# Idle TensorE products around the RMS norms, the column sums of the norm reordered, and the key latent's root and scaling moved by one unit

## The edit

`Squares.sums` issues the column sums of the running sum for all position tiles first, and then waits for the last square and issues its column sums. `root` issues products of the ones tile with the identity, whose result nobody reads, on TensorE: six ahead of the sums, three behind them (ahead of the wait for the reciprocal) and eight behind the spreading products. They write the accumulator bank of the next linear layer's second unit, whose first product clears it. In `in_proj` the key latent's root and reciprocal move from behind unit 3 to behind unit 2, and its scaling from behind unit 4 to behind unit 3.

```diff
--- before.py
+++ after.py
@@ -549,11 +549,12 @@
             pe.wait_ge(*token)
         pe.wait_ge(*self.added.at(self.nk - 2))
         for t in range(self.n // P):
-            out = c.bank(7, 1, NC + t)
-            pe.matmul(out, c.RS[:, t * P:(t + 1) * P], c.ONES[:, 0:1], start=True, stop=False)
-            if t == 0:
-                pe.wait_ge(*self.squared.at(self.nk))
-            mm = pe.matmul(out, self.place(self.nk - 1)[:, t * P:(t + 1) * P], c.ONES[:, 0:1], start=False, stop=True)
+            pe.matmul(c.bank(7, 1, NC + t), c.RS[:, t * P:(t + 1) * P], c.ONES[:, 0:1], start=(t == 0), stop=False,
+                      skip_group_check=True)
+        pe.wait_ge(*self.squared.at(self.nk))
+        for t in range(self.n // P):
+            mm = pe.matmul(c.bank(7, 1, NC + t), self.place(self.nk - 1)[:, t * P:(t + 1) * P], c.ONES[:, 0:1], start=False,
+                           stop=True, skip_group_check=True)
         mm.then_inc(*self.summed.up())
         return self.summed.at(1)
 
@@ -631,7 +632,16 @@
 
     @block.tensor
     def _(pe):
+        b = banks_of(c.pos + 1, n, 3)[0]
+        for token in c.bank_free.get(b, ()):
+            pe.wait_ge(*token)
+
+        def idle_products(count):
+            for _ in range(count):
+                pe.matmul(c.bank(b, P), c.ONES[:], c.ID[:], start=True, stop=True)
+        idle_products(6)
         summed.append(squares.sums(pe))
+        idle_products(3)
         for token in c.bank_free.get(6, ()):
             pe.wait_ge(*token)
         pe.wait_ge(*rec.at(1))
@@ -639,6 +649,7 @@
             out = c.bank(6, P, t * P) if t < 4 else c.bank(7, P, (t - 4) * P)
             mm = pe.matmul(out, c.RC[:, 8 + t:9 + t].broadcast_to([P, P]), c.ID[:], start=True, stop=True)
         mm.then_inc(*spread.up())
+        idle_products(8)
         c.bank_free[6] = [over]
         c.bank_free[7] = [over] if nt > 4 else [sqrt.at(1)]
 
@@ -1045,20 +1056,20 @@
     def scalar2(act, j):
         if j == 0:
             knorm.square(act, 0, done.at(1))
-        if j == 3:
-            knorm.root(act)
         if 2 <= j <= 4:
             qnorm.square(act, j - 2, done.at(j + 1), (None, knorm.added, qnorm.added)[j - 2] and
                          (None, knorm.added, qnorm.added)[j - 2].at(1))
+        if j == 2:
+            knorm.root(act)
         if j == 5:
             qnorm.root(act)
             if sets:
                 sets[0].copy(act)
 
     def vector2(dve, j):
+        if j == 2:
+            knorm.invert(dve)
         if j == 3:
-            knorm.invert(dve)
-        if j == 4:
             knorm.apply(dve)
         if j == 5:
             qnorm.invert(dve)
```

## What the kernel has to compute

```python
def rms_norm(x, g):
    y = x * lax.rsqrt(jnp.mean(x * x, axis=-1, keepdims=True) + NORM_EPS)
    return y * g

# first block, each of 2 layers (x: 512 x 1024, ctx: 256 x 1024)
h  = modulate(rms_norm(x, g_mix[l]), sh1, sc1)
f_in, c_q, c_kv, k_rope_raw = split_in_proj(h @ w_in[l])     # widths 256, 384, 128, 32
kv = rms_norm(c_kv, g_kv) @ w_kv_b                           # key latent
q  = rms_norm(c_q, g_q) @ w_q_b                              # query latent
x = x + gt1 * (concat(fourier_mix, attention) @ w_out[l])
x = x + gt2 * conv_ffn(modulate(rms_norm(x, g_ffn[l]), sh2, sc2))
# (ctx goes the same way in layer 0); then x = rms_norm(x, g_final)

# second block, each of 2 layers
mix = mixer(rmsnorm(h, gains[0]))       # gated delta rule and mLSTM, or windowed attention
h = h + rmsnorm(mix, gains[1])
hn = rmsnorm(h, gains[2])
ff = square(relu(hn @ w_up[layer])) @ w_down[layer]
h = h + rmsnorm(ff, gains[3])
h = h + sigmoid(h @ w_ple_gate[layer]) * (p[layer] @ w_ple[layer])
```

## The kernel as it stood

| | before |
|---|---|
| median of 3 runs | 3435.2 us (3422.32 to 3440.33) |
| profiled execution, its own time | 3431.05 us |
| span of the profile | 3428.9 us |
| TensorE busy (PE) | 3220.2 us, 94% |
| VectorE busy (DVE) | 1548.0 us, 45% |
| ScalarE busy (ACT) | 1166.6 us, 34% |
| mean granted TensorE clock | 0.963 |
| chain that ended last, share on PE | 83% |

### Its profile

How to read it: one execution, slowest core, us unless ns; L and a number is a source line. 1 busy time by engine, 2 the same in 40 slices (tenths; PEclk the granted TensorE clock), 3 DMA queues, 4 the chain that set the end, 5 groups by cost and what they waited for, 6 DMA issues and landing times.

```text
span 3428.9 us, 42192 instructions
## 1 busy us (share of the span) xinstructions
PE 3220.2 (94%) x17354; PEld 2536.4 (74%) x17354; DVE 1548.0 (45%) x2331; ACT 1166.6 (34%) x1892; POOL 166.5 (5%) x222
## 2 busy tenths in 40 slices
PE   7898899999999899999999999999999888899998
PEld 5655577887888656678887777877888676688886
DVE  2144535425445345464545444235334456453444
ACT  3134433313223234442434442234222335432232
POOL 0012200000000012100000010000000004100000
PEclk9899999999999899999998999889999999999999
DMA  6500013333212110122232101112223121132231
GB/s 242 208 26 1 1 50 129 118 117 141 68 57 75 65 55 1 37 81 92 95 103 71 62 32 44 38 62 99 87 97 98 56 84 38 68 99 97 94 98 56
DMA packets 74029, 269.26 MB, mean 79 GB/s; under 512 B 9064, under 2 KB 9832, under 8 KB 72560
## 3 DMA queue, kind: packets, MB, share of 16 engines
q1 hardware_dynamic: 73840, 266.57, 22.7%
HBM read 264.44 MB, written 2.10 MB: 78 GB/s over the span
## 4 chain that ended last, share of the span: by engine, by line
PE 83%; DVE 7%; issue 4%; ACT 3%; DMA 1%; POOL 1%; SPq 0%; ACTq 0%; DVEq 0%; POOLq 0%
PE PS L393 63%; PE PS L1285 2%; PE PS L1262 2%; PE PS L1188 2%; PE PS L480 2%; DVE room L1468 1%; PE PS L1272 1%; PE PS L585 1%; PE PS L1242 1%; POOL room L2584 1%; DMA RING<-in_stream 1%; PE PS L640 1%; DMA room<-in_w_ada 1%; PE PS L2910 1%; DVE H L2804 1%
## 5 line engine op out<-in xcount | busy, mean ns | idle before, releaser
L393 PE MATMUL PS<-room,WHI 128*128 128x512 f32 (+1 forms) x7200 | 2044.9, 381 | 58.3 <-DVE room L715 13.8
L393 PEld LDWEIGHTS PS<-room,WHI 128*128 128x128 f32 x7200 | 1272.7, 191 | 350.9 <-issue 91.8
L393 PE MATMUL PS<-room,WLO 128*128 128x512 f32 (+1 forms) x3600 | 1247.3, 376 | 0.0
L393 PEld LDWEIGHTS PS<-room,WLO 128*128 128x128 f32 x3600 | 641.0, 191 | 127.2
L349 DVE TENSOR_TENSOR WLO<-RING,WHI 128x1024 fp32r<-128x1024 f32 x371 | 455.0, 1227 | 374.4 <-ACT WHI L340 373.2
L340 ACT ACTIVATE WHI<-RING 128x1024 fp32r<-128x1024 f32 x371 | 390.1, 1054 | 544.5 <-PE PS L393 534.6
L831 DVE SCALAR_TENSOR_TENSOR H<-PS,VEC,H 128x511 f32<-128x511 f32 (+1 forms) x132 | 83.1, 657 | 309.0 <-ACT H L809 309.0
L809 ACT ACTIVATE H<-PS,VEC 128x512 f32<-128x512 f32 (+1 forms) x132 | 88.4, 704 | 350.5 <-PE PS L393 350.5
L1262 PE MATMUL PS<-room 96*128 96x256 f32 (+1 forms) x432 | 154.3, 476 | 11.2 <-ACT SQ L1373 7.7
L774 DVE SCALAR_TENSOR_TENSOR X<-PS,MOD,X 128x512 f32<-128x512 f32 x96 | 60.5, 658 | 221.6 <-PE PS L393 221.5
L1468 DVE TENSOR_REDUCE room<-PS 128x1 f32<-128x768 f32 (+1 forms) x120 | 101.9, 849 | 100.8 <-PE PS L1262 100.3
(11 more groups left out here) (354 smaller groups left out, 2667.4 us busy)
## 6 DMA issues: line engine op xcount, KB each, us to landing
RING<-in_stream SPq DMA_DIRECT2D x370, 512.0 KB, 3.5
room<-in_w_ada SPq DMA_DIRECT2D x84, 512.0 KB, 5.6
H<-in_w_ada SPq DMA_DIRECT2D x12, 512.0 KB, 4.5
room<-in_consts SPq DMA_DIRECT2D x4, 1024.0 KB, 9.7
room<-in_wq SPq DMA_DIRECT2D x2, 1728.0 KB, 6.9
X<-in_x_in SPq DMA_DIRECT2D x2, 1536.0 KB, 9.5
room<-in_wple SPq DMA_DIRECT2D x2, 1024.0 KB, 5.0
out_dram<-H SPq DMA_DIRECT2D x8, 256.0 KB, 2.0
```

The lines of the kernel that those rows point to most:

```text
L393: mm = pe.matmul(acc, wt[:, w], xt[:, k * xw + lo:k * xw + lo + q], start=(k == 0 and z == 0), stop=(k == kt - 1 and z == 2))
```

## Timing with the edit

Run time went down by 1.2%.

| | before | after |
|---|---|---|
| median | 3435.3 us (3422.32 to 3440.33, 4 runs) | 3388.9 us (3386.09 to 3392.42, 4 runs) |
| profiled execution, its own time | 3431.05 us | 3392.42 us |
| span of the profile | 3428.9 us | 3390.3 us |
| TensorE busy | 3220.2 us | 3228.5 us |
| mean granted clock | 0.963 | 0.977 |

The ratio is 0.9884 (95% interval 0.9855 to 0.9913): faster by 1.2%, or 40 us, give or take 10; the medians are 46 us apart and the two profiled executions 39 us. TensorE's busy time rose by 8 us although 187 idle products were added (11 norms with 17 each); the mean granted clock is higher, so other products ran less often at half clock.

The account below looks back on a forecast made before the run. TensorE, busy 94% of the span and carrying the chain of waits, was taken to bound the kernel. Norms 20, projection waits 16 and clock behind them 6 sum to 42 us, so 3435 becomes 3393 us, range 3373 to 3414.

Parts of the forecast that it names:

- The new order of the column sums: Norms: issuing the running sum's columns first was taken to be worth some 0.1 us each.
- The waits in the projections, 16 us: Input projections: key latent's scaling (9.2 us) and root (6.9 us) one unit sooner are ready when TensorE arrives, saving 16 us.
- The clock behind those waits, 6 us: Input projections: each wait is followed by a half-clock stretch, as at 132 us; another 6 us of these counted as saved.
- Norms, 20 us: All 11 norms: idle products keep the clock up, 1.8 us saved a norm, 20 us in all.
- The estimate of a norm where TensorE sets the pace, 3 us: Read near 2692 us: products keeping the clock up save 1.0 us on the spreading and 2 us on the restart.
- The forecast that VectorE would absorb the restart where a norm feeds an up-projection: After the two norms feeding an up-projection VectorE sets the pace, so a faster restart is absorbed; no separate size given.
- The first norm: First norm: may even pay for the idle products instead of gaining; no size given.
- The late squares: Norms with late squares: may even pay for the idle products; no size given.
- The strongest way to the other side: Clock falls despite products: they overrun by 2 us a norm (22 us), eat the projections' 16 us; 3441 us; slower 0.02.

## Review

### Why the prediction was right, and which terms were mis-sized

The prediction was 3393 us (3373 to 3414), faster; measured were 3388.9 us and a ratio of 0.9884. The main cause of the gain is the key latent's norm moved one unit sooner in the two input projections: with that part alone the kernel took 3399.7 us beside 3427.0 us of the kernel before (0.9916, interval 0.9902 to 0.9930). The idle products alone gave 3408.2 us (0.9940, 0.9925 to 0.9954). The product of the two ratios, 0.9857, lies just inside the interval of the whole (0.9855 to 0.9913), so the parts together explain all of the gain and, if anything, more. The new order of the column sums was not tried alone; a gain from it is not seen, as the wait for the running sum is 3.7 us in the whole change and 3.6 us with the idle products and the old order.

That the median came within 4 us of the forecast is in part luck: the clock behind the projections' waits was put too low and the norms, by what the traces place there, too high, and the two misses cancel.

**The waits in the projections, 16 us: right.** TensorE's waits for the key latent's root (6.9 us) and scaling (9.2 us) are gone in the profile after, and no other wait took their place in the projections.

**The clock behind those waits, 6 us: too small by half.** The projections gained 27.0 us between the two traces (14.9 and 12.1), and 29.0 us with this part alone (17.0 and 12.0), so the clock returned 11 to 13 us. The kernel before shows the price: its first wait was followed by 0.50 at 108 to 112 us, its second by 0.50 from 128 to 136 us. With the waits kept in time and filled with idle products the kernel still gained 9 us (0.9972, 0.9956 to 0.9987), which the clock explains. The prediction looked at one row at half clock and guessed; each of the four waits had some 3 to 10 us at 0.50 around and behind it (worked out from the granted clock of windows of 4 us), and products that run there take twice their time. The Trainium skill, "TensorE: Matmul & The Clock Gate", in the section on what is actually happening, says that "the default state is throttled, and activity releases the throttle"; by that sentence a wait is paid twice, and the trace agrees with its 0.50 behind the waits and 1.00 before them. It is not the whole account of this case: with the waits gone the clock still fell to 0.57 (120 to 124 us) behind 2.7 us of one-column sums, with TensorE busy all the time. So the 11 to 13 us are what was left after such falls.

**Norms, 20 us: inside what the idle products gave when timed alone, but twice what the traces place there.** Timed alone the products gave 16 to 26 us; on top of the projections' part they gave some 11 us. The traces place about 10 us at the eleven norms, 0.9 us each and not 1.8. Of the rest, 7 us arose in the recurrences, whose clock differs between executions; whether the products have any part in that is open.

- The estimate of a norm where TensorE sets the pace, 3 us, fits the third and fourth norm, which gave 2.7 and 3.1 us.
- The second norm gave 2.5 us and lost them in the same layer. TensorE came to a product that needs a transfer of `w_ada`, waited 4.01 us for it instead of 1.92, and then ran at 0.50. Without the eight products behind the spreading it went on at the same time, 534.18 instead of 534.20 us. The prediction has no term for a transfer that sets the pace.
- At the very norm that the estimate was read from, near 2692 us, it failed. The layer did start warm (0.71 us for its first two products instead of 1.19, idle time 0.98 us instead of 4.06). But what comes behind it is a gated embedding, where TensorE stops at a product that waits for ScalarE, and ScalarE is behind eight tiles that VectorE hands over at 1.86 us each. TensorE got there sooner and waited 3.1 us instead of 1.2, then ran at 0.50 in the middle of the layer. Together with the column sums and the spreading this norm lost 1.1 us. Without the eight products behind the spreading TensorE waited 0.2 us there and the norm gained 0.9 us. The last norm lost 1.5 us, but by a fall of the clock that a kernel without products in its norms has at the same place.
- The forecast that VectorE would absorb the restart where a norm feeds an up-projection held: after the seventh norm the saving was 41.26 us when VectorE scaled the first tile and 41.26 us 60 us later, so the warm start added nothing.
- The first norm came out even: nine products stand ahead of its spreading and made VectorE's first scaling 2.0 us later, and the warmer layer gave these 2 us back. The kernel was 1.1 us late there, but had been so since 16 us of the span, when its first transfer landed later. The late squares did not pay; the fifth and sixth norm, around them, gave 5.7 us together.

**The strongest way to the other side** (the clock falls in spite of the products) occurred in places. At the second, third, sixth and ninth norm the spreading still ran at 0.50 for most or all of its time (208 to 231 ns from one instruction to the next, against 122 at 1.00), and at the norm near 2692 us the clock fell in the middle of it, so that the eight products behind it took 3.29 us and not 2. The second and third norm gained 2.5 and 2.7 us up to the start of their layers all the same, since these started at 1.00.

### What to carry to other kernels

A wait of TensorE costs its length and then the half-clock stretch behind it: here 16 us of waits hid 11 to 13 us of clock, so look for waits in the middle of a busy stretch and take them away before anything is filled in. Idle products give back the clock but not the wait (9 us instead of 27), and they pay only where TensorE sets the pace of what follows; where another engine or a transfer does, a warm start is absorbed or moves the gap to a later place, where the clock falls after all (3.1 us of waiting instead of 1.2 in a gated embedding, 4.0 instead of 1.9 at a transfer). To see which it is, subtract the start times of the same instruction in two traces: a saving that stays at 41.26 us through a whole layer shows that TensorE's earlier start there bought nothing. Carry the subtraction on until the layer has ended: behind the second norm 2.5 us were saved, and 15 us later they were gone.

### What the runs showed of the hardware

- The granted clock can be low with TensorE busy all the time. In the recurrences, many of whose products have 64 columns, its mean was 0.52 over 20 us with 20.00 us busy, and in the profiles of the five other kernels between 0.59 and 0.91 at about the same place. By pairs of instructions that stretch moved by -5 to +7 us between kernels that don't differ there. That it makes much of the spread of 3420 to 3436 us among runs of one kernel is likely, but was not shown.
- With the clock at 0.50, one-column sums left it there: between 1853 and 1863 us of before TensorE was busy without a break in such sums, at 0.50 all the way (11 instructions in 2 us).
- Products can be spaced differently at the same granted clock. In the feed-forward layer ahead of the third norm, which no edit touches, the mean from one instruction to the next was 177.0 ns before and 174.8 ns after, at 1.00 in both; of the four other kernels two had 177.1 ns and two 175.0. Over that layer this makes 2 to 3 us. Its cause was not looked into.
- At the start of the kernel the granted clock's row is no guide. Between 61 and 65 us of before it says 1.00, but 8 products start in 2 us, as at 0.50 elsewhere; from 65 us on it is 13. After the change 13 products start from 64 us on, at the same 1.00 in the row.
